# Differential heads' norm: squares split in two halves and summed through a block of ones, reciprocals of whole tiles in pieces

## The edit

ScalarE, not VectorE, copies a differential head's mix from bank 7. ScalarE squares it, and the squares are split into a high half (ScalarE) and a low half (VectorE). Two matmuls of a 128x128 block of ones with the halves sum the squares and leave the sum on every partition. ScalarE copies the sums of the first three heads to a tile of 128x512 a head and takes their roots together in step 20; the last head's root is taken straight from the bank. VectorE takes the reciprocals of the 128x512 tiles in steps 21 to 28, two heads whole and two in pieces of 128, 128 and 256 columns, and multiplies the heads in steps 21, 24, 25 and 28. The spreading matmuls are gone, and with them a wait of the mix. In the early output products, the last head's product comes after two others.

```diff
-        d_squares = place("d_squares", [P, DIFF_HEADS, S], at=O_AT + 4 * S * 4)
+        d_sq_hi = place("d_sq_hi", [P, DIFF_HEADS, S], F32R, at=O_AT + 4 * S * 4)
+        d_var = place("d_var", [P, DIFF_HEADS, S], at=O_AT + 4 * S * 4)
+        d_sq = place("d_sq", [P, 2, S], at=O_AT + 4 * S)
+        d_sq_lo = place("d_sq_lo", [P, 2, S], F32R, at=O_AT + 4 * S)
...
+        ones_r = place("ones_r", [P, P], F32R, at=arena_bytes - 5 * P)
...
-        OUT_EARLY = [(m, kt) for m in range(3) for kt in (4, 5, 6, 7, 0, 1)] + [(m, 2) for m in range(3)]
+        OUT_EARLY = [(m, kt) for m in range(3) for kt in (4, 5, 6, 0, 1, 7)] + [(m, 2) for m in range(3)]
...
-        def spread_at(k):
-
-            return {4 * 5 + 2: 0, 4 * 5 + 3: 1, 4 * 6 + 2: 2, 4 * 6 + 3: 3}.get(k)
-
+        def normed_at(k):
+
+            return {4 * 5 + 1: 0, 4 * 6: 1, 4 * 6 + 1: 2, 4 * 7: 3}.get(k)
+
+
+        INVERSE_AT = {21: (0, slice(0, S)), 22: (1, slice(0, P)), 23: (1, slice(P, 2 * P)), 24: (1, slice(2 * P, S)),
+                      25: (2, slice(0, S)), 26: (3, slice(0, P)), 27: (3, slice(P, 2 * P)), 28: (3, slice(2 * P, S))}
...
@@ ScalarE, step k = 4 g + b @@
                     if b == 2 and 1 <= g <= DIFF_HEADS:
-                        act.wait_ge(d_out, DIFF_HEADS * layer + g)
-                        nc.scalar.activation(d_squares[:, g - 1, :], d_raw[:, g - 1, :], ACT.Square).then_inc(d_sq, 1)
+                        act.drain()
+                        if g >= 3:
+                            act.wait_ge(d_ss, DIFF_HEADS * layer + g - 2)
+                        nc.scalar.activation(d_sq[:, (g - 1) % 2, :], d_raw[:, g - 1, :], ACT.Square)
+                        act.drain()
+                        nc.scalar.activation(d_sq_hi[:, g - 1, :], d_sq[:, (g - 1) % 2, :],
+                                             ACT.Copy).then_inc(d_squared, 1)
+                    if b == 0 and 2 <= g <= DIFF_HEADS + 1:
+                        act.wait_ge(d_ss, DIFF_HEADS * layer + g - 1)
+                        ins = nc.scalar.activation(d_var[:, g - 2, :], bank[7][:, :],
+                                                   ACT.Copy if g <= DIFF_HEADS else ACT.Sqrt,
+                                                   scale=1.0 / P, bias=0.0 if g <= DIFF_HEADS else small[:, 0:1])
+                        ins.then_inc(d_var_in, 1)
+                    if b == 1 and 1 <= g <= DIFF_HEADS:
+                        act.wait_ge(mixed, GROUPS * layer + g)
+                        nc.scalar.activation(d_raw[:, g - 1, :], bank[7][:, :], ACT.Copy)
...
                     if (g, b) == (DIFF_HEADS + 1, 0):
-                        act.wait_ge(d_stat_in, DIFF_HEADS * (layer + 1))
-                        nc.scalar.activation(d_stat[:, :], d_stat[:, :], ACT.Sqrt, scale=1.0 / P,
+                        nc.scalar.activation(d_var[:, 0:DIFF_HEADS - 1, :], d_var[:, 0:DIFF_HEADS - 1, :], ACT.Sqrt,
                                              bias=small[:, 0:1]).then_inc(d_root, 1)
...
@@ VectorE @@
-                    if b == 1 and 1 <= g <= DIFF_HEADS:
-                        dve.wait_ge(mixed, GROUPS * layer + g)
-                        nc.vector.tensor_copy(d_raw[:, g - 1, :], bank[7][:, :]).then_inc(d_out, 1)
+                    if b == 2 and 1 <= g <= DIFF_HEADS:
+                        dve.wait_ge(d_squared, DIFF_HEADS * layer + g)
+                        nc.vector.tensor_tensor(d_sq_lo[:, (g - 1) % 2, :], d_sq[:, (g - 1) % 2, :],
+                                                d_sq_hi[:, g - 1, :].bitcast(F32), ALU.subtract).then_inc(d_split, 1)
+                    if k in INVERSE_AT:
+                        h, part = INVERSE_AT[k]
+                        if k == min(INVERSE_AT):
+                            dve.wait_ge(d_root, layer + 1)
+                        nc.vector.reciprocal(d_var[:, h, part], d_var[:, h, part])
+                    h = normed_at(k)
+                    if h is not None:
+                        dve.drain()
+                        nc.vector.scalar_tensor_tensor(
+                            out=d_raw[:, h, :], in0=d_raw[:, h, :], scalar=lam[:, 6 + layer:7 + layer], in1=d_var[:, h, :],
+                            op0=ALU.mult, op1=ALU.mult).then_inc(d_norm, 1)
                     if b == 1 and g > DIFF_HEADS:
                         pair_low(g - 1 - DIFF_HEADS)
-                    if b == 3 and 1 <= g <= DIFF_HEADS:
-                        dve.wait_ge(d_ss, DIFF_HEADS * layer + g)
-                        nc.vector.tensor_copy(d_stat[:, TB * (g - 1):TB * g], bank[7][:, 0:TB]).then_inc(d_stat_in, 1)
-                    if (g, b) == (DIFF_HEADS + 1, 1):
-                        dve.wait_ge(d_root, layer + 1)
-                        nc.vector.reciprocal(d_stat[:, :], d_stat[:, :]).then_inc(d_inverse, 1)
-                    h = spread_at(k)
-                    if h is not None:
-                        dve.wait_ge(d_spread, DIFF_HEADS * layer + h + 1)
-                        nc.vector.scalar_tensor_tensor(
-                            out=d_raw[:, h, :], in0=d_raw[:, h, :], scalar=lam[:, 6 + layer:7 + layer], in1=bank[7][:, :],
-                            op0=ALU.mult, op1=ALU.mult).then_inc(d_norm, 1)
...
@@ TensorE, in mix(g) @@
                     if 1 <= g <= DIFF_HEADS:
-                        pe.wait_ge(d_stat_in, DIFF_HEADS * layer + g)
+                        pe.wait_ge(d_var_in, DIFF_HEADS * layer + g)
                     if g > DIFF_HEADS:
                         pe.wait_ge(of_ready, GROUPS // 2 * layer + g - DIFF_HEADS)
-                        pe.wait_ge(d_norm, DIFF_HEADS * layer + min(2 * (g - DIFF_HEADS), DIFF_HEADS))
...
                 def diff_sums(h):
-                    pe.wait_ge(d_sq, DIFF_HEADS * layer + h + 1)
-                    for b in range(TB):
-                        ins = nc.tensor.matmul(bank[7][:, b:b + 1], d_squares[:, h, P * b:P * b + P], ones[:, 0:1],
-                                               start=True, stop=True)
-                    ins.then_inc(d_ss, 1)
-
-                def diff_spread(h):
-                    pe.wait_ge(d_inverse, layer + 1)
-                    pe.wait_ge(of_ready, GROUPS // 2 * layer + 1 + h // 2)
-                    if h:
-                        pe.wait_ge(d_norm, DIFF_HEADS * layer + h)
-                    for b in range(TB):
-                        at = TB * h + b
-                        ins = nc.tensor.matmul(bank[7][:, P * b:P * b + P], d_stat[:, at:at + 1].to_broadcast([P, P]),
-                                               identity, start=True, stop=True)
-                    ins.then_inc(d_spread, 1)
+                    pe.wait_ge(d_squared, DIFF_HEADS * layer + h + 1)
+                    nc.tensor.matmul(bank[7][:, :], ones_r[:, :], d_sq_hi[:, h, :], start=True, stop=False)
+                    pe.wait_ge(d_split, DIFF_HEADS * layer + h + 1)
+                    nc.tensor.matmul(bank[7][:, :], ones_r[:, :], d_sq_lo[:, h % 2, :], start=False,
+                                     stop=True).then_inc(d_ss, 1)
...
-                    if spread_at(k) is not None:
-                        diff_spread(spread_at(k))
```

More of the change, by code:

```diff
@@ L244, in build @@
         mixed = sem("mixed")
-        d_out, d_sq, d_ss, d_stat_in, d_root, d_norm = (
-            sem(n) for n in ("d_out", "d_sq", "d_ss", "d_stat_in", "d_root", "d_norm"))
-        d_inverse, d_spread = sem("d_inverse"), sem("d_spread")
+        d_squared, d_split, d_ss, d_var_in, d_root, d_norm = (
+            sem(n) for n in ("d_squared", "d_split", "d_ss", "d_var_in", "d_root", "d_norm"))
         od_half, od_ready, of_half, of_ready = (sem(n) for n in ("od_half", "od_ready", "of_half", "of_ready"))
@@ L644, in mixer @@
                         exps(k)
-                    h = spread_at(k - 1)
+                    h = normed_at(k - 1)
                     if h is not None:
@@ L953, in _ @@
             nc.vector.memset(small[:, 2:3], NORM_EPS * RMS_EPS).then_inc(small_ready, 1)
+            nc.vector.memset(ones_r[:, :].bitcast(F32), 1.0)
             def x_copy(m):
@@ L1382, in head_sum @@
             def head_sum(h):
-                pool.wait_ge(d_sq, DIFF_HEADS * DEPTH + h + 1)
+                pool.wait_ge(d_squared, DIFF_HEADS * DEPTH + h + 1)
                 nc.gpsimd.tensor_tensor(hsq[:, 0, :], hsq[:, 0, :], hsq[:, 1, :], ALU.add).then_inc(hsq_added, 1)
@@ L1488, in _ @@
                         ins = nc.scalar.activation(hsq[:, j, :], hm[:, j, :], ACT.Square)
-                    ins.then_inc(d_sq, 1)
+                    ins.then_inc(d_squared, 1)
                 h = at_head(i, 6)
```

## The computation

```python
def _rmsnorm(x, gain):
    x32 = x.astype(jnp.float32)
    y = x32 * lax.rsqrt(jnp.mean(x32 * x32, axis=-1, keepdims=True) + NORM_EPS)
    return (y * gain.astype(jnp.float32)).astype(x.dtype)

# in _hybrid_mixer, with S = 512, DIFF_HEADS = 4, DIFF_V_DIM = 128, FOX_HEADS = 8 of 64:
    o_f, o_d = _causal_block_attention(q_f, k_f, v_f, cum_f, q_d, k_d, v_d, lam)
    o_d = _rmsnorm(o_d, subln) * (1.0 - lambda_init)
    o_f = o_f.transpose(0, 2, 1, 3).reshape(B, S, FOX_WIDTH)
    o_d = o_d.transpose(0, 2, 1, 3).reshape(B, S, DIFF_WIDTH)
    return jnp.concatenate([o_f, o_d], axis=-1) @ w_out
```

## Baseline

| what | before |
|---|---|
| median of 3 runs (us) | 2670.28 (2669.72 to 2670.58) |
| profiled execution: its time, its span (us) | 2671.7, 2669.9 |
| TensorE busy, share of the span | 2656.4 us, 99% |
| VectorE busy | 1392.0 us, 52% |
| ScalarE busy | 1000.6 us, 37% |
| chain that ended last, by engine | TensorE 97%, VectorE 1%, issue 1% |
| granted TensorE clock | 1.00 |

### One profiled run, no edit

One profiled execution on the slowest core, in us unless ns is written; L12 is line 12 of the kernel. 1 busy time (PEld: TensorE's weight loads), 2 busy tenths in 40 slices (PEclk: granted clock), 3 DMA queues, 4 the chain that ended last, 5 costly groups with the idle time before them and its releaser, 6 DMA issues.

```text
span 2669.9 us, 33860 instructions
## 1 busy us (share of the span) xinstructions
PE 2656.4 (99%) x12758; PEld 2185.5 (82%) x12758; DVE 1392.0 (52%) x1939; ACT 1000.6 (37%) x1560; POOL 188.9 (7%) x140
## 2 busy tenths in 40 slices
PE   8999999999999999999999999999999999999999
PEld 7888887888888888888888888888887888888887
DVE  5444258765444335443268765444236657835443
ACT  4222135544222233232245543232235553324553
POOL 0000024101000010000043101000000000010000
PEclk9999999999999999999999999999999999999999
DMA  4222333112322322223232112223222222323111
GB/s 159 97 94 95 102 103 92 60 40 97 100 94 94 100 92 99 94 97 100 95 110 80 56 56 95 94 97 100 95 87 71 83 83 91 103 95 99 60 65 58
DMA packets 70327, 239.18 MB, mean 90 GB/s; under 512 B 8528, under 2 KB 10832, under 8 KB 70224
## 3 DMA queue, kind: packets, MB, share of 16 engines
q1 hardware_dynamic: 69792, 236.91, 26.8%
q10 hardware_dynamic: 432, 0.87, 0.1%
HBM read 230.15 MB, written 2.10 MB: 87 GB/s over the span
## 4 chain that ended last, share of the span: by engine, by line
PE 97%; DVE 1%; issue 1%; ACT 0%; DVEq 0%; DMA 0%; POOL 0%; ACTq 0%; SPq 0%; POOLq 0%
PE bank L394 22%; PE bank L396 21%; PE bank L395 21%; PE score L394 5%; PE score L395 5%; PE score L396 5%; PE flip_bank L394 2%; PE flip_bank L395 2%; PE flip_bank L396 2%; PE score L1126 1%; PE flip_bank L1149 1%; PE score L1851 1%; PE bank L2680 1%; PE score L2648 1%; PE bank L2575 1%
## 5 line engine op out<-in xcount | busy, mean ns | idle before, releaser
L377 DVE TENSOR_TENSOR w_lo<-w_raw,w_hi 128x1024 fp32r<-128x1024 f32 x427 | 527.3, 1236 | 543.7 <-ACT w_hi L337 532.8
L394 PE MATMUL bank<-h_hi,w_hi 128*128 128x512 f32 x1856 | 742.6, 400 | 0.5 <-DVE w_lo L377 0.5
L396 PE MATMUL bank<-h_hi,w_lo 128*128 128x512 f32 x1856 | 724.0, 390 | 0.0
L395 PE MATMUL bank<-h_lo,w_hi 128*128 128x512 f32 x1856 | 722.9, 390 | 0.0
L337 ACT ACTIVATE w_hi<-w_raw 128x1024 fp32r<-128x1024 f32 x427 | 447.6, 1051 | 425.8 <-DMA w_raw<-stream 425.6
L394 PEld LDWEIGHTS bank<-h_hi,w_hi 128*128 128x128 f32 x1856 | 348.9, 188 | 73.7 <-issue 4.0
L396 PEld LDWEIGHTS bank<-h_hi,w_lo 128*128 128x128 f32 x1856 | 348.5, 188 | 74.0
L395 PEld LDWEIGHTS bank<-h_lo,w_hi 128*128 128x128 f32 x1856 | 349.3, 188 | 70.5 <-issue 2.4
L533 ACT ACTIVATE hid_hi<-tmp 128x512 f32 (+1 forms) x88 | 55.6, 632 | 408.7 <-DVE tmp L737 408.7
L731 DVE TENSOR_TENSOR tmp<-bank,rstd 128x512 f32<-128x512 f32 x132 | 91.1, 691 | 148.5 <-PE bank L396 148.2
L394 PE MATMUL score<-h_hi,w_hi 128*128 128x512 f32 x384 | 149.5, 389 | 0.0
(11 more groups left out here) (525 smaller groups left out, 3885.7 us busy)
## 6 DMA issues: line engine op xcount, KB each, us to landing
w_raw<-stream SPq DMA_DIRECT2D x427, 512.0 KB, 3.2
tmp<-tmp SPq DMA_DIRECT2D x64, 64.0 KB, 2.0
x_tok<-x SPq DMA_DIRECT2D x4, 512.0 KB, 7.3
wx_raw<-stream SPq DMA_DIRECT2D x4, 512.0 KB, 4.5
out<-out_tok SPq DMA_DIRECT2D x8, 256.0 KB, 2.0
tmp<-qr SPq DMA_DIRECT2D x16, 64.0 KB, 2.1
tab_in_f<-tables SPq DMA_DIRECT2D x1, 704.0 KB, 10.4
cos_sin<-rope ACTq DMA_DIRECT2D x1, 512.0 KB, 4.2
```

The source lines that it names most:

```text
L377: nc.vector.tensor_tensor(w_lo[:, s, :], w_raw[:, s, :], w_hi[:, s, :].bitcast(F32), ALU.subtract).then_inc(lo_ready, 1)
L394: nc.tensor.matmul(dst, whi, xhi, start=start, stop=False)
L395: nc.tensor.matmul(dst, whi, xlo, start=False, stop=False)
L396: return nc.tensor.matmul(dst, wlo, xhi, start=False, stop=stop)
```

## A guess before measuring

TensorE, busy 99% of the span, was taken to bound the kernel. Removing 15.0 us of matmuls and adding 3.6 us nets -11.4 us; with 1 us allowed for late maxima it predicted 2659.8 us, range 2656.5 to 2667.

## On the chip

The kernel needs nearly the same time, 0.15% less.

The changed kernel takes 2667.14 us (median of 20 runs, 2666.08 to 2668.05), the kernel before 2670.68 us (20 runs, 2669.54 to 2672.06) on the same chips: a ratio of 0.9985, 95% interval 0.9979 to 0.9992. It is 3.5 us faster, where 10.5 us were forecast.

A forecast was written before the change was run, and what follows sets the result against it.

The forecast's parts named there:

- That the change makes the kernel faster: Whole kernel: faster by over 0.2% at chance 0.82, within 0.2% at 0.12, slower at 0.06.
- That VectorE's new work fits in idle time, but for 1 us of late maxima: VectorE in the mixer: 13.4 us of reciprocals a layer stay off the path, with 1 us allowed for late row maxima.
- the divided ones: VectorE's 128-column reciprocal pieces, about 0.84 us each, replace products that waited for spreads; the slower case put 13.4 us on them.
- That every microsecond of removed matmuls counts: TensorE in the mixer: removing sums (0.88 us) and spreads (0.99 us) saves 1.87 us a head, 15.0 us for eight heads.
- without a gap: TensorE in the mixer: its matmuls were said to follow each other with no waiting, so its own work counts.
- The added products: TensorE: two 128x512 products a head, at 0.22 us spacing, add 0.45 us a head and 3.6 us in all.
- the 1 us put aside: Allowance of 1 us in the whole forecast for late row maxima caused by VectorE's new work.

## Review

### Why the prediction was wrong

A mixer runs 32 steps, one for each block of queries; the length of a step goes from its first score product on TensorE to that of the next. The sums are the one-column matmuls that summed a head's squares, the spreads those that put its reciprocals on all partitions.

**Main cause.** The kernel gained 3.5 us (2670.68 to 2667.14) and not 10.5, because in five of the mixer's steps TensorE's own work was not what ended the step: a chain through VectorE was, either hidden behind the removed matmuls or lengthened by the new reciprocals. The reciprocals alone cost 4.3 us: without them the changed kernel took 2662.80 us, with every matmul and every ScalarE pass in place.

**That the change makes the kernel faster: right.** TensorE's chain is 94 to 97% of the span, and the removed matmuls were on it in most steps.

**That VectorE's new work fits in idle time, but for 1 us of late maxima: the step that failed most.** The reciprocals lengthened steps 27 and 29 by 4.4 us, both mixers together. The two whole reciprocals of 3.34 us do lie where VectorE waits for a mix (the product of weights and values), as forecast, and steps 21 and 25 did not change (8.44 and 9.09 us before, 8.44 and 9.09 after). The prediction took the divided ones for substitutes of products that used to wait, and priced 128 columns at about 0.84 us. But in step 28 a piece of 256 columns and its multiply, 2.5 us, take no such place. A piece of 128 columns takes 0.94 us, one of 256 1.75 us, and the prediction did not ask which work of the next step stood behind each. Two of the eight were placed badly:

- The 128 columns in step 26 stand ahead of the row maxima of step 27, behind which comes the last pair's keys. With that one instruction left out, step 27 went from 7.48 to 6.69 us and the kernel took 2664.72 us.
- The 256 columns and the multiply in step 28 stand ahead of the maxima of step 29. Moved by one step, into a wait for a mix, they cost nothing there: step 29 went from 8.58 and 8.23 us to 7.26, and the kernel took 2665.75 us.

**That every microsecond of removed matmuls counts: failed too.** The prediction took the removed groups at their full spacing, 0.88 and 0.99 us a head, 15.0 us in all, because TensorE is busy for 99% of the span and its matmuls follow each other without a gap. But busy does not mean that it could have gone on sooner. In step 27 the scores of the next pair started 0.06 us after GpSimd had cut the low half of that pair's keys (576.67 and 576.73 us): the spread merely filled the time. With the spreads cut out of the kernel before, steps 23 and 27 got shorter by at most 0.14 us, steps 22 and 26 by 0.83 to 0.88 us, and the kernel gained 3.3 us. The sums likewise: with them cut out of the kernel before, steps 7 and 11 got shorter by 0.73 and 0.81 us, but the steps behind them, 8 and 12, longer by 0.56 and 0.52, since VectorE's running sum of the gates and a part of it stand ahead of the row maxima there. With that work moved out of steps 8 and 12 of the changed kernel, they took 4.61 to 4.65 us, where they had taken 4.88 to 5.12.

**A gain that was not forecast: luck.** Without the reciprocals the changed kernel still gains 6.7 us in the four steps that lost a spread (both mixers together), of 7.9 forecast, though the spreads alone, cut out of the kernel before, gave 3.7 there. Most of the difference lies in steps 23 and 27, where ScalarE now takes the head's high half in the step ahead and so comes to the keys sooner (4.25 in place of 4.77 us into step 23). The prediction had no such term; no run tested it alone.

**The added products: sized too small, with little effect.** Two products of 128x512 were put at 0.45 us from the spacing of one product in a long run; between a transpose and a score they take 0.65 us. Each sum still saves 0.31 to 0.39 us in its own step, against 0.43 forecast, 0.6 us less in all.

The sum, by the lengths of steps in the profiled executions, both mixers together:

| term | forecast (us) | measured (us) |
|---|---|---|
| sums, in steps 7, 11, 15, 19 | -3.4 | -2.85 |
| given back in steps 8 and 12 | 0 | +1.32 |
| spreads in steps 22, 23, 26 (6 of 0.99) | -5.9 | -5.01 |
| spread in step 27 (2 of 0.99) | -2.0 | +0.49 |
| step 29 | 0 | +2.18 |
| all other steps | +1 | +0.18 |
| sum | -10.3 | -3.69 |

Steps 27, 29, 8 and 12 hold 6.0 us of the 6.6 us between the two sums (2.5, 2.2 and 1.3). By cause, 3.4 us are the reciprocals' (4.4 less the 1 us put aside), 1.9 the sums' and 1.3 the spreads'. The medians differ by 3.5 us; both profiled executions were about 1 us slower than their medians. The prediction's own terms come to 2659.9 us (2670.28 less 11.4 plus 1), not 2659.8, and its "without a gap" overlooks two waits of 0.3 us for VectorE in the kernel before; neither matters here.

What stays open: the 0.18 us of all other steps, and whether another placing of the pieces would get back all of step 27 (6.44 and 6.45 us without reciprocals, 6.69 and 6.68 without the piece in step 26). Work on VectorE can also be moved to a worse place: with the gates' sum and its parts moved out of steps 8 and 12, steps 10 and 11 grew by 0.6 and 2.2 us and the kernel took 2673.32 us.

### What to carry to other kernels

A matmul that is removed is worth its spacing only if nothing else ends the step: before pricing it, look up when the operands of the next matmul become ready on the other engines, since work that fills such a wait leaves no row among the waits. When work is added to an engine that is half idle, ask for each piece which instruction of the next step stands behind it in that engine's order; 0.94 us straight ahead of row maxima cost 0.8 us of the step, an equal piece ahead of maxima that still waited 0.54 us for their scores cost none, and 2.5 us placed in a wait for a mix cost none.

### What the runs showed of the hardware

A reciprocal on VectorE costs far more per column than a subtraction: 0.94, 1.75 and 3.34 us for 128, 256 and 512 columns, which is 6.3 ns a column ((3343 - 937) ns over 384 columns) beside a fixed 0.13 us, against 0.68 us for a whole subtraction of 512 columns. The Trainium skill ("VectorE: DVE Perf Modes", section "First, the fixed hardware budget") says that the reciprocal runs as an iterative divide with a repeat count of 8; the trace does not show the repeats, only the price for each column.

A multiply by a scalar on VectorE took 1.45 us in place of 0.42 us for the same 128x384 while GpSimd cut the low half of the last pair's queries:

```profile
565.73 1.45 POOL L494 TENSOR_TENSOR q_lo<-tmp,q_hi 128x512 fp32r<-128x512 f32 x1 [19.75 <-ACT q_hi L580]
```

VectorE's multiply began at 565.95 and ended at 567.40, 0.22 us after GpSimd's subtraction (567.18). It stands in the chain of step 27, but its cost there was not measured by itself; the kernel before has a like case, of 1.20 us. The Trainium skill ("SBUF — State Buffer", section "Who interferes with whom") says that whichever of VectorE's two-port operations and GpSimd's starts first holds their shared ports for the whole instruction, and the other is blocked; the trace agrees in that the multiply, which began second, ended just behind the subtraction.
